# Recurrent heads with the inverse, the middle products and the right sides in fp32

## The diff under test

The inverse (`W3`), the gram (`LT`, `LTm`), the middle products (`RQ`) and the right sides (`rhs`) are held as one fp32 tile instead of two bf16 parts. Each group of three bf16 passes becomes one fp32 product. Each pair of a high copy and a low subtraction becomes one copy: head 0 on ScalarE and head 1 on VectorE for the gram, the start and the growth of the inverse, and ScalarE for the middle products and the right sides. The identity and zero operands of the start and the waits follow. The core of the diff:

```
-        W3 = sb("inverses", [P, 2, 2, 3, NCH, P], BF16)
-        LT = sb("low_t", [P, 2, 2, NCH, P], BF16)
-        LTm = sb("low_t_masked", [P, 2, 2, 2, NCH, P], BF16)
-        RQ = sb("between", [P, 2, 2, 2, NCH, P], BF16)
-        eye = sb("inv_start", [P, 2, NCH, P], BF16)
-        rhs = sb("rhs", [P, 2, P], BF16)
+        W3 = sb("inverses", [P, 2, 3, NCH, P])
+        LT = sb("low_t", [P, 2, NCH, P])
+        LTm = sb("low_t_masked", [P, 2, 2, NCH, P])
+        RQ = sb("between", [P, 2, 2, NCH, P])
+        zeros = sb("bank_zeros", [P, S], BF16)
+        rhs = sb("rhs", [P, P])
...
-                def between_low(i, s):
-                    steps.wait("invert", "scalar", i, f"between{s}")
-                    out, bank = between_parts(s, 1)
-                    high, _ = between_parts(s, 0)
-                    invert(dve.tensor_tensor(out, bank, high, ALU.subtract), f"between{s}")
...
+                def grown(i, s):
+                    steps.wait("invert", "tensor", i, f"xlx{s}1")
+                    out, bank = grown_parts(1, i, s)
+                    invert(dve.tensor_copy(out, bank), f"grown{s}1")
...
-                        steps.done("chain", dve.tensor_tensor(rhs[:, 1, :], ps[:, CHAIN, 0:P], rhs[:, 0, :], ALU.subtract), f"rhs{c}")
...
+                def grown(i, s):
+                    steps.wait("invert", "tensor", i, f"xlx{s}0")
+                    out, bank = grown_parts(0, i, s)
+                    invert(act.copy(out, bank), f"grown{s}0")
...
                         for m in range(NCH):
-                            for l in range(2):
-                                pe.matmul(ps[:, bank_x(h, i % 2), m * P:(m + 1) * P], W3[:, h, l, xt, m, :], eye[:, 0, 0, :],
-                                          start=False, stop=m == NCH - 1 and l == 1)
-                        for l in range(2):
-                            ins = pe.matmul(ps[:, bank_xt(h, i % 2), :], eye[:, 0, 0, :], W3[:, h, l, xt].rearrange("p m t -> p (m t)"),
-                                            start=l == 0, stop=l == 1)
+                            pe.matmul(ps[:, bank_x(h, i % 2), m * P:(m + 1) * P], W3[:, h, xt, m, :], k.ident[:],
+                                      start=False, stop=m == NCH - 1)
+                        ins = pe.matmul(ps[:, bank_xt(h, i % 2), :], k.ident[:], W3[:, h, xt].rearrange("p m t -> p (m t)"),
+                                        start=True, stop=True)
...
-                            for n, (one, other) in enumerate(passes(lambda l: left[:, h, l, m, :],
-                                                                    lambda l: blocks(W3[:, h, l, 1], b, 0)[:, m])):
-                                ins = pe.matmul(out, one, other, start=n == 0, stop=n == 2)
+                            ins = pe.matmul(out, left[rows, h, m, :], blocks(W3[rows, h, 1], b, 0)[:, m], start=True, stop=True)
...
-                                for one, other in passes(lambda l: W3[:, h, l, xt, m, :],
-                                                         lambda l: blocks(RQ[:, s % 2, h, l], b, 0)[:, m]):
-                                    pe.matmul(bank, one, other, start=False, stop=True, skip_group_check=True)
+                                pe.matmul(bank, W3[:, h, xt, m, :], blocks(RQ[:, s % 2, h], b, 0)[:, m],
+                                          start=False, stop=True, skip_group_check=True)
...
-                            for one, other in passes(lambda l: RQ[:, s % 2, h, l, m, :],
-                                                     lambda l: blocks(W3[:, h, l, xt], b, 1)[:, m]):
-                                ins = pe.matmul(bank, one, other, start=False, stop=True, skip_group_check=True)
+                            ins = pe.matmul(bank, RQ[:, s % 2, h, m, :], blocks(W3[:, h, xt], b, 1)[:, m],
+                                            start=False, stop=True, skip_group_check=True)
...
-                            for n, (one, other) in enumerate(passes(lambda l: W3[:, h, l, xt, c, :], lambda l: rhs[:, l, rows])):
-                                ins = pe.matmul(ps[:, CHAIN, P + h * HD:P + (h + 1) * HD], one, other, start=n == 0, stop=n == 2)
+                            ins = pe.matmul(ps[:, CHAIN, P + h * HD:P + (h + 1) * HD], W3[:, h, xt, c, :], rhs[:, rows], start=True, stop=True)
```

More of the change, by code:

```diff
@@ L2149, in rwkv_names @@
         chain_tensor += [f"rhs{c}", f"u{c}"] + ([f"state{c + 1}"] if more else []) + [f"y{c}"]
-        chain_scalar += [f"rhs_high{c}", f"u{c}"] + ([f"decayed{c + 1}"] if 1 <= c + 1 < NT - 1 else []) + [f"y{c}"]
-        chain_vector += [f"rhs{c}"] + ([f"state{c + 1}"] if more else [])
+        chain_scalar += [f"rhs{c}", f"u{c}"] + ([f"decayed{c + 1}"] if 1 <= c + 1 < NT - 1 else []) + [f"y{c}"]
+        chain_vector += [f"state{c + 1}"] if more else []
     halves = ["gram1a", "gram1b", "gram0a", "gram0b", "gram2a", "gram2b"]
@@ L2166, in rwkv_names @@
         "invert": {
[L2167 to L2170, removed]
+            "scalar": ["lt0", "x00"] + [n for s in LEVELS for n in (f"between{s}", f"grown{s}0")],
+            "vector": ["lt1", "first", "mask1", "x01"]
+                      + [n for s in LEVELS for n in ([f"mask{s + 1}"] if s < STAGES - 2 else []) + [f"grown{s}1"]],
             "tensor": ["lt0", "lt1", "x00", "x01"] + [n for s in LEVELS for n in (f"lx{s}", f"xlx{s}0", f"xlx{s}1")],
@@ L2264, in rwkv_heads @@
         ones = sb("scan_ones", [P, P])
-        masks = sb("level_masks_16", [P, STAGES - 2, P], BF16)
         wj2 = sb("low_rank_w", [P, 2, 3, P])
@@ L2298, in rwkv_heads @@
         o = sb("heads_out", [P, S])
-        raw = LTm[:].rearrange("p s h l m t -> p (s h l m t)").bitcast(F32).rearrange("p (n d c) -> p n d c", n=2, c=P)
+        raw = LTm[:].rearrange("p s h m t -> p (s h m t)").rearrange("p (n d c) -> p n d c", n=2, c=P)
         def by_chunk(t):
@@ L2318, in bank_xt, with changed @@
             return 1 + 2 * h + slot
-        def changed(h, slot, b, l):
+        def changed(h, slot, b):
             span = 512 - b if slot == 0 else 512 + b
@@ L2324, in changed, with last_grown, grown_parts, between_parts @@
             dims = [[span, 2], [2 * b, 256 // b], [1, b]]
-            inner = bass.AP(W3[:].tensor, W3[:].offset + h * 3072 + l * 1536 + slot * 512 + first, [[6144, P]] + dims)
+            inner = bass.AP(W3[:].tensor, W3[:].offset + h * 1536 + slot * 512 + first, [[3072, P]] + dims)
             bank = bass.AP(ps[:].tensor, ps[:].offset + (1 + 2 * h) * 512 + first, [[4096, P]] + dims)
             return inner, bank
-        def last_grown(h, slot, l):
+        def last_grown(h, slot):
             rows = slice(0, HALF)
-            inner = W3[rows, h, l, xt_at(slot)].rearrange("p m (two b) -> p m two b", two=2)[:, :, 1, :]
+            inner = W3[rows, h, xt_at(slot)].rearrange("p m (two b) -> p m two b", two=2)[:, :, 1, :]
             bank = ps[rows, bank_xt(h, slot), :].rearrange("p (m two b) -> p m two b", m=NCH, two=2)[:, :, 1, :]
             return inner, bank
-        def between_parts(s, l):
+        def grown_parts(h, i, s):
+            return last_grown(h, i % 2) if s == STAGES - 1 else changed(h, i % 2, 1 << s)
+        def between_parts(s):
             b = 1 << s
             rows = slice(HALF, P) if s == STAGES - 1 else slice(0, P)
-            out = RQ[rows, s % 2, :, l].rearrange("p h m (n two b) -> p h (m n) two b", two=2, b=b)[:, :, :, 0, :]
+            out = RQ[rows, s % 2].rearrange("p h m (n two b) -> p h (m n) two b", two=2, b=b)[:, :, :, 0, :]
             bank = ps[rows, BETWEEN, :].rearrange("p (h mn b) -> p h mn b", h=2, b=b)
             return out, bank
-        def passes(left, right):
-            return [(left(0), right(0)), (left(0), right(1)), (left(1), right(0))]
         loaded = tables.loaded
@@ L2357, in rwkv_heads @@
         spilled = k.sem("rw_residual_stored")
-        cleared, cleared_late, eyed, masked = [k.sem(f"rw_{n}") for n in ("cleared", "cleared_late", "eye_ready", "masks_ready")]
+        cleared, cleared_late = [k.sem(f"rw_{n}") for n in ("cleared", "cleared_late")]
         sems = {(part, e): k.sem(f"rw_{part}_{e}") for part in RW_NAMES for e in RW_NAMES[part]}
@@ L2433, in _ @@
                 pool.memset(RQ[:], 0.0)
-                pool.memset(eye[:, 1], 0.0).then_inc(cleared, 1)
+                pool.memset(zeros[:], 0.0).then_inc(cleared, 1)
                 pool.memset(G2[0], 0.0).then_inc(cleared, 1)
@@ L2438, in start_inverse @@
                     steps.begin("invert", i)
-                    if i == 0:
-                        pool.wait_ge(eyed, 1)
                     steps.wait("chain", "tensor", i - 2, f"u{NCH - 1}")
-                    steps.done("invert", pool.tensor_copy(W3[:, :, :, xt_at(i % 2)].rearrange("p h l m t -> p h l (m t)"),
-                                                          eye[:].rearrange("p l m t -> p l (m t)").unsqueeze(1).to_broadcast(
-                                                              [P, 2, 2, NCH * P])), "eye")
```

(101 more changed lines are left out.)

## What the kernel has to compute

```
def wkv7_scan(r, w, k, v, a, b):
    B, _, H, N = r.shape

    def step(state, inp):
        r_t, w_t, k_t, v_t, a_t, b_t = inp
        sa = jnp.einsum('bhvk,bhk->bhv', state, a_t)
        state = (state * w_t[:, :, None, :] + sa[..., None] * b_t[:, :, None, :]
                 + v_t[..., None] * k_t[:, :, None, :])
        return state, jnp.einsum('bhvk,bhk->bhv', state, r_t)
...
def rwkv7_time_mix(z, mu, w0, w2, a0, a2, g2, k_k, k_a, r_k, ln_w, ln_b):
...
    y = wkv7_scan(r_h, heads(decay), k_h, v_h, -kk, kk * a_h)
    mean = jnp.mean(y, axis=-1, keepdims=True)
    var = jnp.mean(jnp.square(y - mean), axis=-1, keepdims=True)
    y = ((y - mean) * lax.rsqrt(var + GN_EPS)).reshape(B, S, RWKV_DIM)
...
```

## Baseline

| What | Value |
|---|---|
| Median of 3 runs | 3048.85 us (3046.53 to 3050.88) |
| Profiled execution, its time and its span | 3045.99 us, 3044.2 us |
| TensorE (PE) busy over the span | 2761.3 us, 91% |
| VectorE (DVE) busy over the span | 2143.8 us, 70% |
| ScalarE (ACT) busy over the span | 1238.6 us, 41% |
| GpSimd (POOL) busy over the span | 936.7 us, 31% |
| Stage of the recurrence, from the first to the last start of `xlx` | 2044.1 to 2499.8 us |

### Its profile

The page is one execution under the profiler, slowest core; times in us unless marked ns, Lnnn a source line. Parts: engine busy times, 40 slices in busy tenths (PEclk is TensorE's granted clock), DMA queues, the critical chain, the costliest instruction groups (busy, mean ns, idle before and its releaser), DMA issues. The chain is left out here.

```text
span 3044.2 us, 53724 instructions
## 1 busy us (share of the span) xinstructions
PE 2761.3 (91%) x20933; PEld 1742.6 (57%) x21115; DVE 2143.8 (70%) x3855; ACT 1238.6 (41%) x2050; POOL 936.7 (31%) x563
## 2 busy tenths in 40 slices
PE   8896998978999999999979999958888887889998
PEld 4443455655677777777745566636766664344444
DVE  6793469998788888888866367746667762577743
ACT  4333334478333333333340367634444432343321
POOL 0762344510555555555410222132333321000000
PEclk9657999999999999999989999978999988999999
DMA  4006434567999999999743322031111113623221
GB/s 143 28 1 220 151 118 149 178 243 276 385 374 365 365 359 358 367 364 363 260 152 95 96 74 60 16 137 35 57 34 34 35 55 125 240 83 111 84 104 49
DMA packets 277672, 513.25 MB, mean 169 GB/s; under 512 B 19376, under 2 KB 166448, under 8 KB 275312
## 3 DMA queue, kind: packets, MB, share of 16 engines
q1 hardware_dynamic: 240624, 376.48, 36.4%
q0 software_dynamic: 36864, 134.23, 11.3%
HBM read 445.05 MB, written 65.60 MB: 168 GB/s over the span
## 5 line engine op out<-in xcount | busy, mean ns | idle before, releaser
L1829 PE MATMUL banks<-gated_lo,v_hi 128*128 128x384 bf16 (+2 forms) x1536 | 335.0, 273 | 0.0
L1829 PE MATMUL banks<-gated_hi,v_lo 128*128 128x384 bf16 (+2 forms) x1536 | 335.0, 273 | 0.0
L1829 PE MATMUL banks<-gated_hi,v_hi 128*128 128x384 bf16 (+2 forms) x1536 | 335.0, 273 | 0.0
L1667 POOL DMA_INDIRECT gathered_u<-in_u_rows,first_tile_rows x128 | 212.3, 1659 | 299.2 <-DVE gathered_dots L1775 157.2
L1672 POOL DMA_INDIRECT gathered_v<-in_v,first_tile_rows x128 | 175.3, 1370 | 201.6 <-DVE x_tokens L1767 181.8
L2470 POOL MEMSET between<- 128x2048 bf16 x48 | 86.7, 1805 | 320.5 <-PE banks L3151 320.5
L1829 PEld LDWEIGHTS banks<-gated_hi,v_hi 128*128 128x128 bf16 x1536 | 150.2, 98 | 55.6
L1816 PE MATMUL banks<-act_hi,u_hi 128*128 128x384 bf16 x512 | 168.1, 328 | 12.0 <-DVE u_lo L1753 12.0
L1737 ACT CAST gated_hi<-gated 128x384 bf16<-128x384 f32 x128 | 65.5, 512 | 253.0 <-DVE gated L1789 242.0
L1767 DVE SCALAR_TENSOR_TENSOR x_tokens<-gathered_v,gathered_weights,x_tokens 128x1024 f32<-128x1024 f32 x128 | 164.1, 1282 | 6.1 <-issue 1.8
L1187 PE MATMUL banks<-act_hi,early_u_hi 128*128 128x384 bf16 x512 | 168.3, 329 | 0.0
(11 more groups left out here) (593 smaller groups left out, 7611.2 us busy)
## 6 DMA issues: line engine op xcount, KB each, us to landing
shared_room<-in_u SPq DMA_DIRECT2D x128, 512.0 KB, 3.9
shared_hi<-in_v SPq DMA_DIRECT2D x64, 512.0 KB
shared_lo<-in_v SPq DMA_DIRECT2D x64, 512.0 KB
gate_tables<-gate_piece SPq DMA_DIRECT2D x12, 2048.0 KB, 8.6
gate_group<-gate_tables SPq DMA_DIRECT2D x32, 768.0 KB
late_raw<-in_ffn_up SPq DMA_DIRECT2D x22, 1024.0 KB, 7.2
early_gelu<-early_gelu_columns SPq DMA_DIRECT2D x64, 192.0 KB, 1.9
gelu_early_rows<-early_gelu SPq DMA_DIRECT2D x32, 384.0 KB
```

The source lines that it names most:

```text
L1667: pool.indirect_dma_start(gu[:, n % GROUP, :], None, u_table, bass.IndirectOffsetOnAxis(ap=rows.index[:, 0, n:n + 1], axis=0)).then_inc(gu ...
L1829: m = pe.matmul(ps[:, bank, to:to + width], v[:, j, cols], w[:, j, tok:tok + width], start=start and n == 0 and to == 0, stop=stop and n = ...
```

## On the chip

Change in run time: +5.2%.

The changed kernel took 3207.66 us (median; 3201.07 to 3217.76) against 3049.86 us before: ratio 1.0515, 95% interval 1.0477 to 1.0552. It is 158 us slower. The prediction had the direction and most of the size; the time lies just above its range (3125 to 3205 us).

A forecast was written before the change was run, and what follows sets the result against it. TensorE was taken as nearly the limit: 48 + 21 = 69 us an iteration, about 71 us with some 5 of 7 us idle absorbed, so +16 us, +125 us over eight; forecast 3170 us, range 3125 to 3205 us.

The forecast's parts named there:

- The bound: Recurrence's stage, eight iterations of some 55 us: TensorE busy 48 us, idle about 7, nearly the limit; VectorE 37 to 39.
- The price and the number of products: TensorE, per iteration: 40 products in lx, 88 in xlx, 8 in the chain at 0.13 us more, +18 us; others +3 us.
- The strongest way to the other side: TensorE: fp32 products packed back to back cost 0.12 us, some 5 us more within idle time; about 3030 us; chance faster 0.04.
- The copies: VectorE loses low-part subtractions of 0.69 us and their waits for ScalarE; some 5 of TensorE's 7 us idle absorbed per iteration.
- The clock: Recurrence's stage, TensorE: fp32 products priced at 0.22 to 0.23 us each; no term for a change of clock.

## Looking back

### Why the prediction was right in direction and short in size

**The cause of the slower kernel** is the price of an fp32 product on TensorE, 0.22 us from start to start at full clock against 0.09 us for the three bf16 passes that it replaced. With the single copies kept and the products done as bf16 passes on the upper halves of the words, the kernel took 2997.1 us; with fp32 products 3207.7 us. The products, with the half clock that came with them, thus cost 211 us, and the single copies gave back some 56 us.

**The bound: right.** The prediction called TensorE nearly the limit in the recurrence's stage. It was busy 397.6 of 455.7 us there before, and 599.8 of 612.8 us after.

**The price and the number of products: right.** The prediction read the price off two fp32 products in the chain of the kernel before and took +21 us an iteration, +168 us over eight iterations. With the clock nearly full in both (0.98 and 0.97), the kernel with fp32 products, those of `xlx` widened to 128 columns, took 3156.9 us and the one with bf16 passes 2997.1 us: +160 us for the products alone. The strongest way to the other side that it named, that products packed back to back take 0.12 us, did not come: packed back to back they took 0.22 us, with 128 columns as with 64. What tells the products apart in the trace is the load of weights. The median fp32 load after, and the bf16 load before, on the line of the same product:

```profile
L3118 PEld LDWEIGHTS banks<-inverses,between x768: 186/193/334, 2047.6 to 2660.5; 128*128 128x128 f32 x192
```

```profile
L3151 PEld LDWEIGHTS banks<-inverses,between x1152: 95/98/133, 2044.1 to 2499.8; 128*128 128x128 bf16 x192
```

The length of a record is no price either: three bf16 loads of 98 ns go with three passes that take 0.09 us together. That loads set the price is argued from these rows and from the doubled columns; no run changed the loads themselves.

**The copies: right in kind, too small.** The prediction let TensorE win back 5 us of idle time an iteration, 40 us in all; with the copies alone the kernel won some 56 us (49 to 63). TensorE's idle time in the stage fell from 58 to 22 us, 36 us less, close to the 40 us. The waits that went were mostly for VectorE's other operations behind the low parts. The stage's clock rose from 0.93 to 0.97 as well and TensorE was busy 10.6 us less, which the sum did not hold.

**The clock: the step that failed.** The prediction priced every new product at the 0.22 us of a row at full clock and had no term for a change of the clock. After the change some 147 us of the stage ran at half clock, where a product takes 0.42 us, against some 64 us before. When 80 of the 88 products of `xlx` in an iteration took 128 columns instead of 64, at the same price each, half-clock time fell to some 22 us and the kernel took 3156.9 us: those 125 us at half clock had cost about 53 us. By ratios to the kernel before, the way from it to the changed kernel is -56 us (copies) + 160 us (products) + 53 us (half clock) = +157 us, where the prediction had -40, +168 and 0 (128 us together, which it wrote as 125). That the three add up to the measured 158 us is no check, as each is the difference of two neighbouring runs. A rougher count goes by the clock alone: 147 us at half clock in place of 64 us are 83 us more, of which half is lost, some 40 us, an estimate; the forecast of 3170 us was 38 us short.

**What stays open** is why the clock falls where it does. In the changed kernel it falls behind short waits of TensorE, four times behind one of 0.94 us at level 1 and twice behind one of 0.80 us at level 2. With the product behind the first of these waits moved, so that the wait was 0.56 us, it fell only behind the second, in five iterations, and came back after some 21 us instead of up to 38 us; the kernel then took 3173.2 us (the traced execution 3190.3 us). With 128 columns in `xlx` the seven waits of 0.9 us stayed, and some 22 us at half clock were left. Both the wait and the products' columns have a part; which of them starts a fall was not settled.

### What to carry to other kernels

Where a product has 128 weights and few columns, read the price of fp32 from start to start in a stream of such products, and not by its columns: here one fp32 product of 64 columns cost as much as seven bf16 passes of 64 columns. One copy instead of two was worth 56 us, but only with a product that is cheap on TensorE, in a run that left the lower halves of the operands out. A sum for a TensorE-bound stage needs a line for the granted clock, since a change that fills TensorE can still bring it down, as here from 0.93 to 0.88; if widening the moving operand leaves the price as it is, it may be worth a try.

### What was not expected of the hardware

- TensorE ran 38 us on end at a granted clock of 0.51 while it was busy 38.00 of 38.00 us.
- An fp32 product with 128 columns took 0.22 us, as one with 64, and with 128 columns in `xlx` the stage's clock was 0.98 instead of 0.88: more columns, 53 us less time.
- In the changed kernel with the wait at level 1 cut from 0.94 to 0.56 us, the clock fell in the traced execution in five of the eight iterations, each time behind the same 0.80 us wait of level 2 and for some 21 us.
